# Dilated attention with the values as weight operand, gates turned ahead of the heads, and a new order of exponentials, roundings and first transfers

**Profile.** One profiled execution on the slowest core, in us unless ns is written; L12 is line 12 of the kernel. 1 busy time (PEld: TensorE's weight loads), 2 busy tenths in 40 slices (PEclk: granted clock), 3 DMA queues, 4 the chain that ended last, 5 costly groups with the idle time before them and its releaser, 6 DMA issues.

```text
span 657.8 us, 10548 instructions; the slowest of 8 cores (652.5 to 657.8 us)
## 1 busy us (share of the span) xinstructions
PE 632.1 (96%) x3854; PEld 559.5 (85%) x3854; DVE 285.1 (43%) x517; ACT 361.4 (55%) x691; POOL 387.4 (59%) x332
## 2 busy tenths in 40 slices
PE   7999999999989999999999999999989999999884
PEld 6888888888978888888899989999979989899563
DVE  3799635535693222222302312312234344343687
ACT  5788446755863454445544655546483434434664
POOL 1333336637757565556556666577786585685473
PEclk8999999999999999999999999999999999999898
DMA  8988444453555677767776767645666333456672
GB/s 230 278 227 255 121 124 104 148 146 95 145 156 140 181 207 189 211 181 190 211 170 170 207 179 209 182 144 172 196 183 181 114 112 113 136 143 208 204 248 75
DMA packets 65878, 113.18 MB, mean 172 GB/s; under 512 B 12087, under 2 KB 18423, under 8 KB 65828
## 3 DMA queue, kind: packets, MB, share of 16 engines
q1 hardware_dynamic: 62992, 106.62, 57.5%
q0 software_dynamic: 2000, 4.79, 2.7%
q10 hardware_dynamic: 836, 1.11, 0.5%
HBM read 111.39 MB, written 6.99 MB: 180 GB/s over the span
## 4 chain that ended last, share of the span: by engine, by line
PE 82%; DVE 7%; ACT 4%; DMA 3%; issue 2%; POOL 1%; DVEq 0%; ACTq 0%; SPq 0%
PE ps L1566 24%; PE ps L1488 5%; PE ps L1491 5%; PE ps L1494 5%; PE ps L1515 5%; PE ps L1516 4%; PE ps L1517 4%; PE ps L1463 4%; PE ps L1464 4%; PE ps L1462 4%; PE ps L1629 2%; PE ps L1696 1%; PE ps L1705 1%; DMA xta<-in_x_t 1%; PE ps L1670 1%
## 5 line engine op out<-in xcount | busy, mean ns | idle before, releaser
L647 POOL TENSOR_TENSOR w_lo<-w_raw,w_hi 128x512 fp32r<-128x512 f32 x236 | 311.0, 1337 | 193.1 <-ACT w_hi L724 191.3
L724 ACT ACTIVATE w_hi<-w_raw 128x512 fp32r<-128x512 f32 (+1 forms) x314 | 188.0, 622 | 157.1 <-PE ps L1566 38.9
L1566 PE MATMUL ps<-hTa_hi,w_hi 128*128 128x352 f32 (+1 forms) x352 | 93.5, 347 | 5.2 <-ACT hTb_hi L733 3.8
L1566 PE MATMUL ps<-hTa_lo,w_hi 128*128 128x352 f32 (+1 forms) x352 | 88.1, 332 | 0.0
L1051 DVE TENSOR_TENSOR w_lo<-w_raw,w_hi 128x512 fp32r<-128x512 f32 x62 | 54.2, 879 | 77.1 <-ACT w_hi L724 76.8
L1566 PE MATMUL ps<-hTa_hi,w_lo 128*128 128x352 f32 (+1 forms) x320 | 79.9, 331 | 0.0
L1515 PE MATMUL ps<-w_hi,hTa_hi 128*128 128x256 f32 x240 | 68.6, 286 | 0.8 <-POOL w_lo L647 0.7
L1566 PEld LDWEIGHTS ps<-hTa_hi,w_hi 128*128 128x128 f32 x352 | 58.2, 191 | 12.1 <-issue 4.5
L1516 PE MATMUL ps<-w_lo,hTa_hi 128*128 128x256 f32 x240 | 67.2, 280 | 0.0
L1517 PE MATMUL ps<-w_hi,hTa_lo 128*128 128x256 f32 x240 | 67.1, 280 | 0.0
L1566 PEld LDWEIGHTS ps<-hTa_lo,w_hi 128*128 128x128 f32 x352 | 58.4, 190 | 0.0
(11 more groups left out here) (263 smaller groups left out, 1264.5 us busy)
## 6 DMA issues: line engine op xcount, KB each, us to landing
w_raw<-in_w_units SPq DMA_DIRECT2D x274, 256.0 KB, 3.8
w_raw<-in_x_units SPq DMA_DIRECT2D x32, 256.0 KB, 3.5
xta<-in_x_t SPq DMA_DIRECT2D x15, 384.0 KB, 6.1
bias_tables<-bias_rows SPq DMA_DIRECT2D x24, 160.0 KB, 4.2
over_v<-in_w_units SPq DMA_DIRECT2D x14, 256.0 KB, 3.5
w_raw<-in_w_units SPq DMA_DIRECT2D x16, 192.0 KB, 5.6
tab<-bias_tables POOLq DMA_DIRECT2D x12, 256.0 KB, 4.0
xtb<-in_x_t SPq DMA_DIRECT2D x16, 128.0 KB, 6.8
```

The lines of the kernel that those rows point to most:

```text
L647: pool.tensor_tensor(low(u), raw(u), r32(w_hi[:, u % PARTS, :]), ALU.subtract).then_inc(lo_pool, 1)
L724: act.activation(dst[:, 0:n], src[:, 0:n], ACT.Copy).then_inc(hi_done, 1)
L1566: mm = pe.matmul(out_, wt, (thi, tlo)[part], start=first and n == 0 and opens, stop=final and n == len(passes) - 1 and closes)
```

**Timings so far.**

| | value |
|---|---|
| time, median of 3 runs | 659.6 us (658.66 to 659.74) |
| the profiled execution's own time | 659.58 us |
| span of the profiled (slowest) core | 657.8 us |
| spans of all cores | 652.5 to 657.8 us |
| PE busy | 632.1 us (96%) |
| weight loads (PEld) busy | 559.5 us (85%) |
| DVE / ACT / POOL busy | 43% / 55% / 59% |
| chain that ended last, PE's share | 82% |

**Computes.**

```python
h = rmsnorm(x, norm_pre_w)                               # (1, 1024, 2048)
dq, dk, dv, gq, gk, gv, g_lr, mq, gate = split(h @ w_in)
a     = dilated_attention(dq / 8, dk, dv, rel_bias)      # 12 heads of 64; patterns (128,1),(512,4),(2048,16)
                                                         # merged by their softmax denominators
o_gla = gla_attention(...)                               # 4 heads, 128 keys, 256 values, chunks of 64
o_mem = memory_attention(mq / 8, rmsnorm(mem), w_mem_kv) # 4 heads of 64 into 256 memory tokens
mix   = concat([a, o_gla, o_mem])                        # (1, 1024, 2048)
y     = (mix * silu(gate)) @ w_out
return x + rmsnorm(y, norm_post_w)
```

**Modification.** The value product of a dilated head is turned round: the 128x128 block with hi and lo of the values is the weight operand, and the hi and lo parts of the turned exponentials, now side by side in one tile, stream as 256 columns, one matmul per block in place of two. The result is values x queries, so it needs no turning; its four partial products lie in different halves of the partitions and of the columns, and ScalarE moves one half over (`o_moved`) before VectorE adds them (`o_sum`). VectorE scales the gate by the reciprocal denominator, TensorE turns that scaled gate ahead of the second head's values, and VectorE multiplies the two. The rounds of `turn_mix` for the six pairs are gone. The second head's exponential moves from step 5 to step 7; the twin block is copied from the exponentials in place of being exponentiated. For `dv` the rounding of coming units goes between the parts of the evacuation. The larger part of the first transposed activations is issued on SyncE's queue ahead of the other part, in place of ScalarE's queue, and 6 multiplications of ones are added after unit 0. The memory heads stay as they were.

```diff
...
-WARM = 14
+WARM, WARM_BETWEEN = 14, 6
 MIX_ORDER = [b for b in range(N_DIL // 2, KT)] + [b for b in range(N_DIL // 2)]
...
-SPLIT_FIRST = {END[name] - 1 for name in WIDTH if name[0:2] in ("dv", "dk") and name != "dk0"}
+SPLIT_FIRST = {END[name] - 1 for name in WIDTH if name[0:2] == "dk" and name != "dk0"}
+HI_IN_EVAC = {"dv0": 1, "dv1": 1, "dv2": 2}
+HI_DONE_EARLY = {u + 1 for u in SPLIT_FIRST} | {END[name] + v for name, n in HI_IN_EVAC.items() for v in range(n)}
...
-GATE_AT = {END["g0"] - 1: 0, END["g1"] - 1: 1, **{UNITS.index((f"dk{g}", 0)): g + 1 for g in range(1, 6)}, END["dk5"] - 1: 7, max(LAST_PAIR): 8}
-MIX_TURNS = {UNITS.index(("dv2", 5)): 0, UNITS.index(("dv2", 6)): 1, **{UNITS.index((f"dk{g}", 1)): g + 1 for g in range(1, 6)},
-             FIRST["o2"] + 1: 7, max(LAST_PAIR) + 2: 8}
+GATE_AT = {END["g0"] - 1: 0, END["g1"] - 1: 1, UNITS.index(("dk1", 0)): 2}
+MIX_TURNS = {UNITS.index(("dv2", 5)): 0, UNITS.index(("dv2", 6)): 1, UNITS.index(("dk1", 1)): 2}
+MIX_SPLITS = {**MIX_TURNS, **{UNITS.index((f"dk{g}", 0)): g + 1 for g in range(2, 6)}, FIRST["o2"]: 7, max(LAST_PAIR): 8}
 O_COPIES = {("o3", O3_FIRST + 1): "o0", ("o3", O3_FIRST + 2): "o1", ("o3", O3_FIRST + 3): "o2"}
...
 AT_Q, LOGITS_BY_HALF = 0, (2, 4)
-AT_EXPS = {"mem": (3, 5), "dil": (5, 5)}
+AT_EXPS = {"mem": (3, 5), "dil": (5, 7)}
 AT_LOGITS = (2, 4)
...
             sc = sb("sc", [P, 2, KB * P], F32, ph)
-            pT_hi = sb("pT_hi", [P, KB, P], F32R, ph)
-            pT_lo = sb("pT_lo", [P, KB, P], F32R, ph)
+            pT = sb("pT", [P, KB, 2, P], F32R, ph)
             tab = sb("tab", [P, 2, KEYS], F32, ph)
...
+        pT_hi, pT_lo = pT[:, :, 0, :], pT[:, :, 1, :]
+        o_sum = [mix[:, X_GLA + 3 * P * n:X_GLA + 3 * P * n + P] for n in range(2)]
+        o_moved = [mix[:, X_GLA + 3 * P * n + P:X_GLA + 3 * P * (n + 1)] for n in range(2)]
         acc, xsq0, xsq = mix[:, 0:SEQ], mix[:, SEQ:D], [at_b[:, 2 * n:2 * n + 2, :].rearrange("p b c -> p (b c)") for n in range(X_TMP)]
...
         at_hi_done, at_lo_done, gate_w_in, hi_pool, gated = sems("at_hi_done", "at_lo_done", "gate_w_in", "hi_pool", "gated")
-        at_hi_early, at_lo_early, half_least = sems("at_hi_early", "at_lo_early", "half_least")
+        at_hi_early, at_lo_early, part_done = sems("at_hi_early", "at_lo_early", "part_done")
         tab_landed = sems("tab_landed0", "tab_landed1")
...
             return w_lo[:, slot, :] if slot < RAW else vhl[:, n // 2, n % 2 * 4:n % 2 * 4 + 4, :].rearrange("p h c -> p (h c)")
+
+        def turned(r):
+
+            return o_sum[(r - 3) % 2] if r > 2 else ps[:, ROUND_BANK[r], 0:ROUNDS[r][1] * P]
...
                 if u == 0:
+                    sp.dma_start(xta[:, 0, P:TOK_A], x_t[0, :, P:TOK_A]).then_inc(xt_in[0], 16)
                     sp.dma_start(xtb[:, 0, :], x_t[0, :, TOK_A:SEQ]).then_inc(xt_in[0], 16)
...
                             last.then_inc(v_hi, 1)
+                        if i == 0:
+                            for v in range(HI_IN_EVAC[name]):
+                                hi(END[name] + AHEAD + v)
                 elif kind == "dk":
...
                             act.activation(pT_hi[:, b0:b0 + nb, :], ps[:, TB, 0:nb * P].rearrange("p (b c) -> p b c", c=P), ACT.Copy).then_inc(p_hi, 1)
+                    if kind == "dil" and k == AT_VALUES[kind][hd]:
+
+                        act.wait_ge(o_done, n + 1)
+                        mine, other = slice(hd * DH, (hd + 1) * DH), slice((1 - hd) * DH, (2 - hd) * DH)
+                        w = (hd + 1) * P
+                        act.activation(o_moved[g % 2][mine, 0:w], ps[other, OB, 0:w], ACT.Copy).then_inc(o_half, 1)
                     if k == AT_EXPS[kind][hd]:
...
-                            act.activation(sc[:, hd, KEYS:KB * P], sc[:, hd, KEYS - TWIN:KEYS], ACT.Exp, bias=amax[:, hd:hd + 1], scale=-1.0).then_inc(twin_exp, 1)
-                            act.wait_ge(twin_exp, n - N_MEM + 1)
-                        act.activation(sc[:, hd, 0:w], src, ACT.Exp, bias=amax[:, hd:hd + 1], scale=-1.0,
-                                       accum_out=aden[:, hd:hd + 1]).then_inc(exps, 1)
+                            act.activation(sc[:, hd, 0:w], src, ACT.Exp, bias=amax[:, hd:hd + 1], scale=-1.0,
+                                           accum_out=aden[:, hd:hd + 1]).then_inc(exps, 1)
+                            act.wait_ge(exps, n + 1)
+                            act.activation(sc[:, hd, KEYS:KB * P], sc[:, hd, KEYS - TWIN:KEYS], ACT.Copy).then_inc(twin_exp, 1)
+                        else:
+                            act.activation(sc[:, hd, 0:w], src, ACT.Exp, bias=amax[:, hd:hd + 1], scale=-1.0,
+                                           accum_out=aden[:, hd:hd + 1]).then_inc(exps, 1)
...
                 act.wait_ge(m_turned, r + 1)
-                act.activation(mixed(True, b0, nb), ps[:, ROUND_BANK[r], 0:nb * P].rearrange("p (k c) -> p k c", c=P), ACT.Copy).then_inc(m_hi, 1)
+                act.activation(mixed(True, b0, nb), turned(r).rearrange("p (k c) -> p k c", c=P), ACT.Copy).then_inc(m_hi, 1)
...
             act.dma_start(xta[:, 0, 0:P], x_t[0, :, 0:P]).then_inc(cols_in, 16)
-            act.dma_start(xta[:, 0, P:TOK_A], x_t[0, :, P:TOK_A]).then_inc(xt_in[0], 16)
             act.preload_act_table_set("natural_log_exp_and_others")
...
             for u in range(NU):
-                if u - 1 not in SPLIT_FIRST:
+                if u not in HI_DONE_EARLY:
                     hi(u + AHEAD)
...
                     evac(name)
-                if u in MIX_TURNS:
-                    mix_hi(MIX_TURNS[u])
+                if u in MIX_SPLITS:
+                    mix_hi(MIX_SPLITS[u])
                 if u == NU - 1 - AHEAD:
...
                     j, (c, n), at, heads = r, GATE_COLS[r][0], 0, (g_mixed, 1)
-                elif r == 2:
+                else:
                     j, (c, n), at, heads = 3, GATE_COLS[3][1], 2 * P, (head_done, N_MEM)
-                else:
-                    p = r - 3
-                    j, c, n, at, heads = 2 + p // 4, p * P, P, p % 4 * P, (head_done, N_MEM + 2 * p + 2)
                 dve.wait_ge(evac_act, SEC_NO[f"g{j}"] + 1)
...
                 dve.wait_ge(m_hi, r + 1)
-                dve.tensor_tensor(mixed(False, b0, nb), ps[:, ROUND_BANK[r], 0:nb * P].rearrange("p (k c) -> p k c", c=P),
+                dve.tensor_tensor(mixed(False, b0, nb), turned(r).rearrange("p (k c) -> p k c", c=P),
                                   r32(mixed(True, b0, nb)), ALU.subtract).then_inc(m_lo, 1)
...
                         dve.tensor_tensor_reduce(sc[:, hd, c], ps[:, LB + hd, 0:KEYS // 2], tab[:, hd, c], 1.0, 3e38,
-                                                 ALU.add, ALU.min, least[:, hd, half:half + 1]).then_inc(half_least, 1)
+                                                 ALU.add, ALU.min, least[:, hd, half:half + 1]).then_inc(part_done, 1)
                         if half == 1:
-                            dve.wait_ge(half_least, 4 * g + 3 + hd)
+                            dve.wait_ge(part_done, 6 * g + 3 + hd)
                             dve.tensor_tensor(amax[:, hd:hd + 1], least[:, hd, 0:1], least[:, hd, 1:2], ALU.min).then_inc(negmax_done, 1)
...
                                               r32(pT_hi[:, b0:b0 + nb, :]), ALU.subtract).then_inc(p_lo, 1)
-                    if k == AT_VALUES[kind][hd]:
-
+                    if kind == "dil" and k == AT_TURN[kind][hd][1]:
+
+                        j, c = 2 + g // 4, (2 * g + hd) * DH
                         dve.wait_ge(exps, n + 1)
...
                         dve.wait_ge(den_done, n + 1)
-                        c = (2 * g + hd) * DH + (0 if kind == "dil" else X_MEM)
+                        dve.wait_ge(evac_act, SEC_NO[f"g{j}"] + 1)
+                        scaled = dve.tensor_scalar(mix[:, c:c + DH], sg[:, j % 2, g % 4 * P + hd * DH:g % 4 * P + (hd + 1) * DH], arden[:, hd:hd + 1], None, ALU.mult)
+                        if hd == 1:
+                            scaled.then_inc(gated, 1)
+                    if kind == "dil" and k == AT_VALUES[kind][hd]:
+
+                        mine, total = slice(hd * DH, (hd + 1) * DH), o_sum[g % 2]
+                        first, second = (ps[mine, OB, 0:P], ps[mine, OB, P:2 * P]) if hd == 0 else (ps[mine, OB, 0:P], o_moved[g % 2][mine, P:2 * P])
+                        dve.wait_ge(o_done, n + 1)
+                        dve.wait_ge(o_half, n + 1)
+                        dve.tensor_tensor(total[mine, :], first, o_moved[g % 2][mine, 0:P], ALU.add).then_inc(part_done, 1)
+                        dve.wait_ge(part_done, 6 * g + 5 + hd)
+                        dve.tensor_tensor(total[mine, :], total[mine, :], second, ALU.add).then_inc(head_done, 1)
+                        if hd == 1:
+                            dve.wait_ge(head_done, n + 1)
+                            dve.tensor_tensor(total, total, ps[:, OB, 2 * P:3 * P], ALU.mult).then_inc(m_turned, 1)
```

(48 more changed lines are left out.)

**Forecast.** The prediction took TensorE to bound the kernel, busy 632.1 of 657.8 us. Its terms, 7.9 + 2 + 1.3 + 0.5 - 1.2 = 10.5 us less, gave 649.1 us, range 645.0 to 654.5 us.

**After the run.** Run time stayed within half a per cent, down by 0.45%.

| | before | after |
|---|---|---|
| time, median of 6 runs each | 658.58 us | 655.41 us (655.11 to 656.68) |
| ratio of the times | | 0.9955, interval 0.9938 to 0.9973 |
| span of the slowest core | 657.8 us | 653.3 us |
| TensorE busy | 632.1 us | 625.0 us |

The change makes the kernel 3.2 us faster, where 10.5 us were forecast; the time lies above the range.

What follows compares the result with a forecast made beforehand.

Steps and rivals of the forecast that it cites:

- TensorE sets the pace, so what leaves its queue shortens the end almost one for one: Whole kernel: TensorE, busy 632.1 of 657.8 us, hardly waits outside the first 20 us and last stage; removed work shortens the time.
- term of nothing for the turned gates: Gate transposition on TensorE: turned gates replace the turned pairs one for one, so no gain was counted.
- 72 blocks give 7.9 us: Value products of 12 heads of 6 blocks: each block saves a 0.11 us matmul, 7.9 us in all.
- The transfer and the clock at the start give 3.3 us: Kernel start: earlier context activations take 2 us off TensorE's wait; keeping the clock up saves 1.3 us.
- Small waits, above all for the exponentials, give 0.5 us: Later second-head exponential and shorter VectorE work per round may save up to 1.5 us of waits; 0.5 us counted.
- 1.2 us off for the longer chain and the last pair: Longer way between heads' values, and last-pair saving (1.3 us) possibly lost to weight splitting: 1.2 us taken off the gain.
- The strongest way to be slower: ScalarE rounds weights later, TensorE waits about 1 us per 12 heads, start gains nothing, splitting lost: about 662 us; slower 0.05.

**Why the prediction was wrong.**

The main cause: the change put a small new operation of VectorE, the scaling of the gate by the reciprocal denominator, directly ahead of TensorE's next work, in a form that is held up while GpSimd works. It took 0.26 us when free and up to 4.3 us beside GpSimd on the slowest core (4.65 us on another). TensorE waited 6.0 us for it on the slowest core, and a further 1.5 us went because the granted clock was 0.50 for 3.4 us after the longest wait, in which TensorE stood idle for 3.5 us. With GpSimd's additions to the bias tables cut, which leaves the key mask out for five of the six pairs, the changed kernel takes 648.7 us in place of 655.4, inside the forecast range, while the same cut leaves the kernel before as it was (ratio 1.0001, 0.9988 to 1.0013). With only the form of the scaling changed, on the same engine, in the same place and behind the same waits, no wait for it is left and two runs took 651.2 and 652.3 us.

Point by point:

- *TensorE sets the pace, so what leaves its queue shortens the end almost one for one.* This is the step that failed, with its term of nothing for the turned gates. It held only while nothing new came between TensorE and the other engines. The prediction had turned gates for turned pairs "one for one, no gain", and so priced the transposition but not what it waits for, which came to 6.0 us of waiting and 1.5 us at the low clock. Before, VectorE did the gating in one unit and TensorE turned the result in a later one, and waited for it 0.7 us in all; now the transposition of the gate stands in TensorE's queue right ahead of the second head's values, behind a VectorE operation that starts at 595.70 us, about 1 us before TensorE wants its result (600.14 - 3.49 = 596.65 us).
- *72 blocks give 7.9 us.* The mechanism is right, the size a little high. The distance between two starts inside the row of six, 0.22 us, was taken for all of them, and 0.11 us for the new one. In the chain six pairs of products took 1.26 us and six new products take 0.71 us: 12 x 0.55 = 6.6 us. With no wait for the scaling left, the stages of pairs 1 to 3 took 1.4 to 1.5 us less each than before, which is these 1.1 us and the small waits.
- *The transfer and the clock at the start give 3.3 us.* Too high: with only the start changed, the kernel before gained 1.6 us (ratio 0.9976, 0.9964 to 0.9988). Both terms were read from the slowest core. Between the slowest cores of the two kernels the first context products started 2.8 us sooner and ran at the full clock. But the next unit then waited 1.68 us for its weights to be split, and in the median of the eight cores it started only 1.5 us sooner. From 7 to 20 us the DMA engines were busy throughout in both kernels, at 295 GB/s, and ScalarE was busy for 11.5 of 13 us. Work that starts sooner meets the next limit here. In the kernel before the first 24 context products took 6.47 us, with the granted clock at 0.50 (1.2 GHz) from 12 to 16 us, and a later set took 3.74 us at 1.00 (2.4 GHz). In that low stretch a matmul that streams 256 columns is followed by the next start after 0.21 us (12.54 to 12.75 us), and at 1.00 after 0.11 us (17.93 to 18.04 us). The Trainium skill (TensorE: Matmul & The Clock Gate, section "Wait — 56ns, not 53.3ns?") has matmuls at the low clock start about twice as far apart as at the high one, and these two distances agree.
- *Small waits, above all for the exponentials, give 0.5 us.* Low: TensorE's wait fell from 1.5 to 0.3 us.
- *1.2 us off for the longer chain and the last pair.* A cost was seen at the right place, between a head's values and the next work, but too small and for another reason. In the last pair little was lost: from its query transposition to the last matmul the median of the cores took 35.5 us, against 36.5 before. As for the place between the heads, split weights and the length of the chain were thought of, not an operation that stands still. The strongest way to be slower had ScalarE late by its in-order queue. TensorE's new waits were for VectorE's scaling. The 662 us given for that way do not add up either: 1 us at each of 12 heads and the 3.3 us of the start make 649.1 + 12 + 3.3 = 664.4 us or more.
- The sum again, with measured terms: 6.6 + 1.2 + 1.6 = 9.4 us gained, 6.0 + 1.5 = 7.5 us lost, 1.9 us left. Measured were 3.2 us. The terms come from single cores and the time from the slowest of eight, so the 1.3 us between the two stay open. That 9.4 us lies near the forecast of 10.5 us is in part luck: the values and the start were taken too high, the waits for the exponentials too low, and 1.2 us were taken off, of which the runs show only a part, in the last pair.

That it is a matter of the operands and the form, not of a late operand, is shown by three comparisons. The scaling in the plain form took up to 4.65 us from SBUF to SBUF, 0.28 us in all 96 cases (8 cores, 12 each) in the form that also sums, and 0.35 us on ScalarE. The addition of the partial sums took 0.28 us wherever one operand was in PSUM and up to 3.8 us where both were in SBUF, in the same trace and by the same line. And with its operand moved to PSUM it took 0.295 us every time. In the long cases traced GpSimd ran operations from SBUF to SBUF all the while. The Trainium skill (SBUF — State Buffer, section "Who interferes with whom") states that VectorE and GpSimd share a pair of SBUF ports, held as an exclusive lock for a whole instruction. By the same section of the Trainium skill an SBUF-to-SBUF scaling can take the lock, and an operation with two SBUF inputs contends with a GpSimd operation that reads SBUF, whereas one with an operand in PSUM, or the summing form of the scaling, does not. Which operations were caught in these runs agrees with that. How long they were caught does not end with one instruction: the scaling at 595.70 us was held through the rest of one GpSimd operation and two more behind it.

Mending one operation does not end it, since others are caught as well. In the kernel before, on a core that was not the slowest, the low part of the keys already took 4.63 us beside GpSimd, and TensorE waited 3.6 us for it; with the additions cut it took at most 1.6 us on any core. With the scaling in the summing form and the addition's operand in PSUM, the slowest of the profiled cores waited 4.1 us for the low part of the keys, two SBUF operands again, which took 4.83 us for work of 0.51 us, and the time was no better than with the scaling alone (ratio 0.9884, 0.9866 to 0.9902; the two runs with the scaling alone have a median of 0.9887). Only taking GpSimd's additions away brought 648.7 us. How much of the rest a better place for these additions would give was not tried. Nor was the new value product timed by itself; its 6.6 us come from the chains of the two traces.

**What to carry to other kernels.**

Before an operation of VectorE is put right ahead of TensorE's next work, look at where its operands lie and what GpSimd does in that stretch: the plain scaling from SBUF to SBUF waited here through several GpSimd operations, 4.3 us for 0.26 us of work. A busy share of 46% for VectorE says nothing about this, and the profile counts the time as busy, not as idle (4.30 us of busy VectorE at 595.70 us), so compare minimum and maximum duration of the line. And a matmul put one for one in another's place still has to be priced by what it waits for.

**What the runs showed of the hardware.**

- VectorE was not let in between GpSimd operations that follow each other without a gap: at 595.70 us it asked while one of 1.28 us ran, and it ended at 600.00 us, behind two more. In pair 1 it was let in at the first boundary: the second table addition is recorded from 522.11 us, and the scaling, asked for at 520.58 us, ended at 522.20 us. So the wait can outlast the GpSimd operation that was running; what decides between the two was not found.
- The summing form of the scaling takes 0.28 us, the plain one 0.26 us when free: the form that was never held up beside GpSimd costs 0.02 us here, plus 0.08 us for the read of its sum.
- Cores that run the same program differ in how long they are caught: with the scaling in the summing form, the second head's second addition lasted at most 1.3 us on one core and 2.8 to 3.8 us on the other seven, and the last matmul ended between 635.7 and 642.1 us. The time is that of the unluckiest core.
